# A third tile home and two more value homes in layer 1 of a two-layer decoder step

## Chip, cores and metric

The kernel runs on one core of a Trainium2 chip. The metric is the device time of one execution in microseconds (us); the kernel before has a median of 2697.13 us over 3 runs.

## The reference

One inference step of a two-layer decoder for a prompt of 512 rows and 8 sample sequences of 4 tokens each, so R = 544 rows of 1024 features, all in float32. Layer 0 is sliding-window attention beside a Mamba-2 scan, then an MLP. Layer 1, which the change touches, is this (cut):

```
h = rmsnorm(x) ; q, k, v = split(h @ odd_w_in)      # 3 groups x 16 heads x 64, each of q, k and v
for g, (window, dilation) in enumerate(((128, 1), (512, 4), (2048, 16))):
    prompt: each row attends to 129 keys at stride `dilation`, with ALiBi
    sample: 4 new tokens of 8 sequences attend to the cached keys and values
            cache_dil{g}_k / _v (8 sequences, 128 / 512 / 2048 rows, 16 heads x 64)
out = sum over g of o_g, weighted by the softmax denominators of the groups
x = x + out @ odd_w_out ; x = x + squared_relu_mlp(rmsnorm(x))
```

The updated caches are outputs too.

## The kernel before, in words

Products in float32 are made of three TensorE (PE) products of rounded halves: high by high, low weight by high x, high weight by low x. So each weight tile is loaded by SP into `w_raw`, ScalarE (ACT) copies its high half into `w_hi` (L1328), and VectorE (DVE) subtracts that to make `w_lo` (L2000 or L2004, `split_odd`). All three have two slots of 8 KB in each partition.

**Tiles and slots.** Layer 1's projections are 40 such tiles (`ODD`, 1 MB each): in each of four quarters (`qd`, four heads of each group) nine tiles of q, k and v, and in the second to the fourth an output tile of the quarter before; the last output tile is tile 39. The tiles 0 to 38 take two slots z each, of eight parts; `odd_group` runs a tile's 96 matmuls of 128x272 (L2795) and calls `beside(z, part)` after each part, which puts the other work of PE there by tables: prompt scores and turns (`PIECE`), small sample steps (`SMALL_AT`), and `times_unit` (`UNITS_AT`). Slots 78 to 88 hold such work alone, and tile 39 follows. PSUM has two halves for the projections: before chunk n of a tile, PE waits until DVE has drained the chunk two before (`drained`, count `chunk0(i) + n - 1`). DVE does that in `drain` (L2051 to L2055) in its own written order.

**Items.** The sample queries by the cached keys are 96 items. SP loads each one in two transfers, `uq` (L955, the query's rows repeated over partitions) and `uk` (L960), both in two buffers; POOL multiplies them (L2894), and DVE sums (`item_out`, L2093). An item of slot z + 1 is loaded in SP's slot z. Its `uq` waits for the sum of the item two before, its `uk` for that item's product.

**Values.** The sample probabilities by the cached values are 160 units, 40 for each quarter. SP loads a unit (`load_v`, L974) into one of the homes `v_raw`; ACT makes its high half (L1350), DVE its low half (L2167), and PE multiplies (L2757). The homes form a ring (`RING`): three homes in the first three quarters, eleven in the last. A unit's load stands in SP's order where the unit that held its home is used (`LOAD_AT`), and waits until that one has been multiplied (`v_mm`). The orders of the halves and of PE's uses (`SPLIT_AT`, `UNIT_AT`) don't depend on the ring.

**SP's order.** SP is one queue, in order: for each slot z, first the weight tile `z // 2 + 2` if z is even (`load_odd`, L947, waits `w_lo_done`: both halves of tile i - 2 are made), then the value loads and the items of slot z + 1, in the two groups of this loop:

```
for z in range(N_TAIL):
    if z % 2 == 0 and z // 2 + 2 < len(ODD):
        load_odd(z // 2 + 2)
    items = ITEM_AT.get(z + 1, ())
    for units, keys in (((0, 1), items[:1]), ((2,), items[1:])):
```

Once in each quarter DVE also makes the factors by which the three groups are merged (`factors_diff`, 16 small copies L2121).

Of the kernel before, what the change touches and what calls it, by code (L numbers as in the profile page):

```python
# [271 lines left out]

UNITS = [(0, 0), (1, 0), (1, 2), (2, 0), (2, 2)]
N_UNITS = len(UNITS) * NB
N_RING = (3, 3, 3, 11)


def sample_units():
# [29 lines left out]
RING, USES, LOAD_AT, _n = {}, {}, {}, {}  # L308
for _u in range(4 * N_UNITS):
    _qd, _x = _u // N_UNITS, _u % N_UNITS  # L310
    RING[_u] = _u % 3 if _qd < 3 else _x % N_RING[3]
    _n[RING[_u]] = _n.get(RING[_u], 0) + 1
    USES[_u] = _n[RING[_u]]
    _s, _p = UNIT_AT[_u - N_RING[_qd]] if _x >= N_RING[_qd] else (SLOT0[_qd] + 19, 0)
    LOAD_AT.setdefault((_s, ("early", "mid", "late").index(when(_p))), []).append(_u)
# [35 lines left out]
def build(nc, a, o, scratch):  # L351

    ctx = ExitStack()
    with ctx:
# [13 lines left out]
        B0 = pos  # L368
        b_hi = at("b_hi", pos, [P, KC, R], F32R); pos += KC * ROW
        b_lo = at("b_lo", pos, [P, KC, R], F32R); pos += KC * ROW  # L370
        w_raw = at("w_raw", pos, [P, 2, KC, GW]); pos += 2 * KC * GW * 4
        w_hi = at("w_hi", pos, [P, 2, KC, GW], F32R); pos += 2 * KC * GW * 4
        w_lo = at("w_lo", pos, [P, 2, KC, GW], F32R); pos += 2 * KC * GW * 4
        norm_w = at("norm_w", pos, [P, 5, KC]); pos += 5 * KC * 4
        rstd = at("rstd", pos, [P, R]); pos += ROW
        S0 = pos
# [149 lines left out]
        for n in range(8):  # L526
            v_raw.append(at(f"v_raw{3 + n}", A0 + 4096 * n, [P, 2, 2, 2 * P]))
            vs.append(at(f"vs{3 + n}", A0 + 4096 * n, [P, 2, 2, 2 * P], F32R))
        q = pos
        consts = over_a("consts", [P, N_CONSTS])  # L530
        sink = over_a("sink", [P, 16])
# [57 lines left out]
        t_mm = sem("t_mm")  # L589
        t_done = sem("t_done")  # L590
        pv_mm = sem("pv_mm")
        sink_mm = sem("sink_mm")
        sink_set = sem("sink_set")
        z_in = sem("z_in")
        z_silu = sem("z_silu")
# [19 lines left out]
        so_hi = sem("so_hi")  # L615
        so_rdy = sem("so_rdy")
        c1_in = sem("c1_in")
        c1_done = sem("c1_done")
        s1_mm = sem("s1_mm")
        nm1_done = sem("nm1_done")  # L620
        p1_done = sem("p1_done")
# [13 lines left out]
        smx_neg = sem("smx_neg")  # L635
        smx_exp = sem("smx_exp")
        smx_done = sem("smx_done")
        v_in = [sem(f"v_in{n}") for n in range(11)]
        v_hi = sem("v_hi")
        v_lo = sem("v_lo")  # L640
        v_mm = sem("v_mm")
# [108 lines left out]
        def pad_all(K):  # L750
            return p_all[:, K % 2].rearrange("p j (h l t) -> p j h l t", h=4, l=2)

        def out1_view(t, sl):

            return t[:, sl].rearrange("p (k q) f -> p k (q f)", k=2)

        k1, v1 = o["k1"], o["v1"]

# [4 lines left out]
        def _(sp):  # L763
# [172 lines left out]
            def load_odd(i):  # L936
                kind, g, qd = ODD[i]
                G = G0["odd"] + i
                sp.wait_ge(w_lo_done, G - 1)
                if kind == "o":  # L940
                    src = a["odd_w_out"].rearrange("(c p) f -> p c f", p=P)[:, 2 * qd:2 * qd + 2]
                    dst = out1_view(w_raw, G % 2)
                else:
                    f0 = 3072 * "qkv".index(kind) + 1024 * g + 256 * qd
                    src = a["odd_w_in"].rearrange("(c p) f -> p c f", p=P)[:, :, f0:f0 + GW]
                    dst = w_raw[:, G % 2]
                sp.dma_start(dst, src).then_inc(w_loaded[G % 2], 16)  # L947

            def load_item(n, qd, g, b):
# [12 lines left out]
            def load_v(U):  # L962

                qd, b, (g, t) = U // 40, U // 5 % 8, UNITS[U % 5]
                cols = slice(256 * qd, 256 * qd + 256)
                if U % 40 >= N_RING[qd]:
                    sp.wait_ge(v_mm, U - N_RING[qd] + 1)
                elif RING[U] < 3:
                    wait(sp, v_mm, 40 * qd)
                else:  # L970
                    sp.wait_ge(mm_done, chunk0(ENTRY["o", 0, 2]))
                n = 2 if g else 1
                src = a[f"dil{g}_v"][b].rearrange("(i r) f -> i r f", r=DIL[g])[:, t:t + n, cols]
                sp.dma_start(v_raw[RING[U]][:, 0:n, 1], src).then_inc(v_in[RING[U]], 16)  # L974
# [3 lines left out]
# [5 lines that stand above are left out]
                    for turn in units:  # L983
                        for U in LOAD_AT.get((z, turn), ()):
                            load_v(U)
                    for n, qd, g, b in keys:
                        load_item(n, qd, g, b)
            mlp_loads(1)
            for h in range(4):
                sp.wait_ge(y_out, 2 * h + 2)  # L990
# [5 lines left out]
        def _(act):  # L996
# [325 lines left out]
            def split_odd(i):  # L1322

                G = G0["odd"] + i + 1
                act.wait_ge(w_loaded[G % 2], 16 * (G // 2 + 1))
                act.wait_ge(mm_done, chunk0(i))
                scale = HEAD_DIM ** -0.5 if i + 1 < len(ODD) and ODD[i + 1][0] == "q" else 1.0
                nc.scalar.activation(w_hi[:, G % 2], w_raw[:, G % 2], ACT.Copy, scale=scale).then_inc(w_hi_done, 1)  # L1328

            def exp1(p):  # L1330

# [128 lines left out]
        def _(dve):  # L1460
# [128 lines left out]
            def sinks():  # L1589

                nc.vector.tensor_scalar(sink_d[:], ident[0:16, 0:16], c_at["sink"], None, ALU.mult).then_inc(sink_set, 1)
                dve.wait_ge(sink_mm, 1)
                st.link(nc.vector.tensor_copy(sink[:], mp[:, 3, 0:16]))
                nc.vector.tensor_scalar(nsink[:], sink[:], -1.0, None, ALU.mult)
                for h in range(4):
                    rows = slice(NS * h, NS * h + NS)
                    z = nc.vector.tensor_copy(sink_r[rows], sink[rows].rearrange("p (b h) -> p b h", h=4)[:, :, h])
                st.link(z)
                nc.vector.tensor_scalar(nsink_r[:], sink_r[:], -1.0, None, ALU.mult).then_inc(sink_set, 1)
# [389 lines left out]
            dve.wait_ge(c1_in, 16 * 17)  # L1989
            nc.vector.tensor_scalar(dists[:, 0], dists[:, 0], 4.0, None, ALU.mult)  # L1990
            nc.vector.tensor_scalar(sdist[:, P:2 * P], sdist[:, P:2 * P], 4.0, None, ALU.mult)
            nc.vector.tensor_scalar(sdist[:, 2 * P:3 * P], sdist[:, 2 * P:3 * P], 16.0, None, ALU.mult).then_inc(c1_done, 1)
            dve.wait_ge(c1_done, 1)

            def split_odd(i):

                G = G0["odd"] + i + 1
                dve.wait_ge(w_hi_done, G + 1)
                if i + 1 < len(ODD) and ODD[i + 1][0] == "q":
                    nc.vector.scalar_tensor_tensor(out=w_lo[:, G % 2], in0=w_raw[:, G % 2], scalar=HEAD_DIM ** -0.5,  # L2000
                                                   in1=w_hi[:, G % 2].bitcast(F32), op0=ALU.mult,
                                                   op1=ALU.subtract).then_inc(w_lo_done, 1)
                    return
                nc.vector.tensor_tensor(w_lo[:, G % 2], w_raw[:, G % 2], w_hi[:, G % 2].bitcast(F32),  # L2004
                                        ALU.subtract).then_inc(w_lo_done, 1)

            def drain(i, c):
# [237 lines left out]
        def _(pe):  # L2245
# [159 lines left out]
            for z in range(N_PROJ):  # L2405
# [5 lines left out]
                for part in range(8):  # L2411
                    for j, (w, x) in enumerate(((w_hi, a_hi), (w_lo, a_hi), (w_hi, a_lo))):
                        for h in range(2):
                            m = nc.tensor.matmul(gp[:, c, h, 0:HALF], w[:, G % 2, part, c * P:(c + 1) * P],  # L2414
                                                 x[:, part, h * HALF:(h + 1) * HALF], start=part == 0 and j == 0,
                                                 stop=part == 7 and j == 2)
                    if part == 7:
                        m.then_inc(mm_done, 1)
                    if (z, part) == (0, 0):
                        dt_turned()  # L2420
                    if (z, part) == (0, 5):
                        dt_sums()
                    if (z, part) == (1, 7):
                        pe.wait_ge(dt_parts, 4)
                        pe.wait_ge(sink_set, 1)
                        nc.tensor.matmul(mp[:, 3, 0:16], ones[0:16, :], sink_d[:], start=True, stop=True).then_inc(sink_mm, 1)
                    if (z, part) == (2, 7):
                        pe.wait_ge(sink_set, 2)
                    for what, T, i in SSD_PE.get(8 * z + part, ()):
                        if what == "rows":  # L2430
                            rows_of(T)
                        elif what == "y":
                            y_of(T, i)
                        elif what == "c_h":
                            c_times_h(T, i)
                        elif what == "y_s":
                            y_of_sample(T)
                        else:
                            state_of(T, i)
# [334 lines left out]
            def odd_group(i):  # L2774
# [2 lines left out]
                G = G0["odd"] + i  # L2777
                sl = G % 2
                pe.wait_ge(w_lo_done, G + 1)
                hi, lo = (out1_view(w_hi, sl), out1_view(w_lo, sl)) if kind == "o" else (w_hi[:, sl], w_lo[:, sl])  # L2780
                for c in range(2):
                    for part in range(8):
                        if kind == "o":
# [255 lines left out]
```

## Time and profile before

| | |
|---|---|
| median of 3 runs | 2697.13 us (2691.34 to 2697.24) |
| profiled execution, its span | 2683.5 us |
| runs' median less that span | 13.6 us |
| PE busy | 2356.8 us (88%) |
| DVE busy | 1540.5 us (57%) |
| ACT busy | 815.1 us (30%) |
| POOL busy | 430.1 us (16%) |
| mean HBM traffic | 259 GB/s |
| layer 1's projections and attention | from about 1298 to 2283 us of the span |

The profile is one execution; its span runs from the first to the last record. Busy times are of one engine each and overlap. The stages are told apart by the lines that run in them; layer 1's part begins with the first matmul of L2795.

### The profile page before, as it was taken

To read this page: it belongs to the slowest core of one execution; us is meant where nothing else is said; L and a number is where in the kernel's file an instruction comes from. 1 tells how busy PE (TensorE), PEld (TensorE's weight loads), DVE (VectorE), ACT (ScalarE), POOL (GpSimd) and SP (SyncE) were. 2 spreads that over 40 slices of the span, in tenths; PEclk is the share of its full clock that TensorE was granted. 3 is DMA by queue.
4 is the path that set the end of the run, shared out by engine and by line. 5 is a ranking of instruction groups with operands and counts; after the bars stand their busy time and mean duration, and the time that the engine had idled before them with its cause. 6 is when DMAs were issued, how large, how long until landed. Compare 5 with 4: busy or idle time off the path is not lost.

```text
span 2683.5 us, 41975 instructions
## 1 busy us (share of the span) xinstructions
PE 2356.8 (88%) x17196; PEld 2160.2 (80%) x17196; DVE 1540.5 (57%) x2269; ACT 815.1 (30%) x1610; POOL 430.1 (16%) x289
## 2 busy tenths in 40 slices
PE   4988888777989999999988978978888885999997
PEld 4986766566778999999988867877877763999997
DVE  4785666565654634435555776576476656543444
ACT  3332323335333312213223432433333343212221
POOL 1000322211111100000153243133223401000000
PEclk9998898887999999999999999988899977999999
DMA  4125556552323677787576576367447732777775
GB/s 148 63 78 188 204 201 234 195 181 68 121 90 126 228 266 266 250 274 257 172 241 215 189 236 232 115 205 245 142 159 247 247 91 81 267 250 267 263 253 186
DMA packets 283994, 519.33 MB, mean 194 GB/s; under 512 B 19152, under 2 KB 255040, under 8 KB 279872
## 3 DMA queue, kind: packets, MB, share of 16 engines
q1 hardware_dynamic: 272528, 324.45, 38.1%
q10 hardware_dynamic: 5888, 177.91, 18.3%
q0 software_dynamic: 5440, 15.08, 1.7%
q8 instruction: 93, 1.52, 0.2%
q14 instruction: 45, 0.37, 0.0%
HBM read 483.76 MB, written 210.80 MB: 259 GB/s over the span
## 4 chain that ended last, share of the span: by engine, by line
PE 57%; DVE 15%; issue 9%; DMA 7%; ACT 6%; POOL 3%; SPq 1%; ACTq 0%; DVEq 0%; POOLq 0%
PE gp L2273 30%; PE gp L2795 7%; DMA uk<-in_dil_k 5%; PE gp L2414 5%; PE gp L2590 4%; POOL uq L2894 2%; DVE vs L2167 2%; DVE cacc L1573 2%; DVE sc_t L2093 2%; PE mp L2682 1%; ACT w_hi L1328 1%; PE mp L2369 1%; PE mp L2757 1%; ACT w_hi L1005 1%; ACT e L1342 1%
## 5 line engine op out<-in xcount | busy, mean ns | idle before, releaser
L2273 PE MATMUL gp<-a_hi,w_hi 128*128 128x272 f32 x1456 | 303.6, 290 | 13.6 <-DVE cin L1562 12.5
L2273 PE MATMUL gp<-a_lo,w_hi 128*128 128x272 f32 x1456 | 302.0, 289 | 0.0
L2273 PE MATMUL gp<-a_hi,w_lo 128*128 128x272 f32 x1456 | 301.0, 288 | 0.0
L2894 POOL TENSOR_TENSOR uq<-uq,uk 128x1024 f32<-128x1024 f32 x96 | 245.4, 2557 | 318.9 <-DMA uk<-in_dil_k 318.8
L2795 PE MATMUL gp<-a_hi,w_hi 128*128 128x272 f32 x1152 | 259.4, 308 | 0.0
L2795 PE MATMUL gp<-a_hi,w_lo 128*128 128x272 f32 x1152 | 246.2, 296 | 0.0
L2795 PE MATMUL gp<-a_lo,w_hi 128*128 128x272 f32 x1152 | 245.7, 296 | 0.0
L2273 PEld LDWEIGHTS gp<-a_hi,w_hi 128*128 128x128 f32 x1456 | 230.0, 189 | 16.4 <-DVE cin L1562 14.2
L2273 PEld LDWEIGHTS gp<-a_hi,w_lo 128*128 128x128 f32 x1456 | 229.7, 189 | 0.0
L2273 PEld LDWEIGHTS gp<-a_lo,w_hi 128*128 128x128 f32 x1456 | 228.0, 189 | 0.0
L2795 PEld LDWEIGHTS gp<-a_hi,w_hi 128*128 128x128 f32 x1152 | 196.1, 198 | 22.6 <-issue 4.5
L2273 PE MATMUL gp<-b_lo,w_hi 128*128 128x272 f32 x1024 | 212.0, 288 | 0.0
L2273 PE MATMUL gp<-b_hi,w_hi 128*128 128x272 f32 x1024 | 211.7, 288 | 0.0
L2273 PE MATMUL gp<-b_hi,w_lo 128*128 128x272 f32 x1024 | 211.1, 288 | 0.0
L2167 DVE TENSOR_TENSOR vs<-v_raw,vs 128x512 fp32r<-128x512 f32 (+1 forms) x160 | 142.4, 907 | 91.7 <-ACT vs L1350 90.6
L1302 ACT ACTIVATE w_hi<-w_raw 128x2048 fp32r<-128x2048 f32 x63 | 120.2, 1908 | 230.3 <-PE gp L2273 230.3
L2795 PEld LDWEIGHTS gp<-a_hi,w_lo 128*128 128x128 f32 x1152 | 189.5, 197 | 0.0
L2795 PEld LDWEIGHTS gp<-a_lo,w_hi 128*128 128x128 f32 x1152 | 188.4, 197 | 0.0
L1785 DVE TENSOR_TENSOR x_t<-x_t,gp 128x544 f32<-128x544 f32 x88 | 63.3, 720 | 208.5 <-PE gp L2273 186.9
L1952 DVE TENSOR_TENSOR w_lo<-w_raw,w_hi 128x2048 fp32r<-128x2048 f32 x62 | 142.1, 2292 | 66.7 <-ACT w_hi L1302 66.2
L2093 DVE TENSOR_REDUCE sc_t<-uq 128x16 f32<-128x1024 f32 x96 | 115.4, 1214 | 89.4 <-POOL uq L2894 89.4
L2273 PEld LDWEIGHTS gp<-b_hi,w_hi 128*128 128x128 f32 x1024 | 161.0, 188 | 0.0
(383 smaller groups left out, 4567.7 us busy)
## 6 DMA issues: line engine op xcount, KB each, us to landing
out_dil_ks<-in_dil_k ACTq DMA_DIRECT2D x32, 2044.0 KB
out_dil_vs<-in_dil_v ACTq DMA_DIRECT2D x32, 2044.0 KB
uq<-tmp_rows SPq DMA_DIRECT2D x96, 512.0 KB, 4.6
w_raw<-in_odd_w_in SPq DMA_DIRECT2D x36, 1024.0 KB, 8.2
w_raw<-in_w_up SPq DMA_DIRECT2D x32, 1024.0 KB, 7.9
w_raw<-in_w_down SPq DMA_DIRECT2D x32, 1024.0 KB, 8.0
uk<-in_dil_k SPq DMA_DIRECT2D x64, 512.0 KB, 6.4
v_raw<-in_dil_v SPq DMA_DIRECT2D x128, 256.0 KB, 3.5
```

The source lines that it names most:

```text
L1005: nc.scalar.activation(w_hi[:, s1], w_raw[:, s1], ACT.Copy, scale=scale).then_inc(w_hi_done, 1)
L1302: nc.scalar.activation(w_hi[:, s1], w_raw[:, s1], ACT.Copy, scale=scale).then_inc(w_hi_done, 1)
L1573: ins = nc.vector.scalar_tensor_tensor(out=cacc[:, c, 0:COUT], in0=cin[:, c, j:j + COUT], scalar=wb[:, 0, j:j + 1], in1=cacc[:, c, 0:COUT] ...
L1785: nc.vector.tensor_tensor(xc, xc, gp[:, n % 2, :, 0:HALF], ALU.add).then_inc(drained, 1)
L1952: nc.vector.tensor_tensor(w_lo[:, s1], w_raw[:, s1], w_hi[:, s1].bitcast(F32), ALU.subtract).then_inc(w_lo_done, 1)
L2093: nc.vector.tensor_reduce(sc_t[:, g].rearrange("p (h n) -> p h n", n=NS)[:, :, b * NT:(b + 1) * NT].rearrange("p h t -> p t h"), uq[:, n % ...
L2167: nc.vector.tensor_tensor(t[:, 0:n, 1], v_raw[RING[U]][:, 0:n, 1], t[:, 0:n, 0].bitcast(F32), ALU.subtract).then_inc(v_lo, 1)
L2273: m = nc.tensor.matmul(gp[:, c, h, 0:HALF], w[:, sl, k, c * P:(c + 1) * P], x[:, k, h * HALF:(h + 1) * HALF], start=n < 2, stop=n >= 46)
L2414: m = nc.tensor.matmul(gp[:, c, h, 0:HALF], w[:, G % 2, part, c * P:(c + 1) * P], x[:, part, h * HALF:(h + 1) * HALF], start=part == 0 and ...
L2590: m = nc.tensor.matmul(gp[:, c, h, 0:HALF], w[:, G % 2, part, c * P:(c + 1) * P], x[:, h * HALF:(h + 1) * HALF], start=part == 0 and j == ...
L2795: m = nc.tensor.matmul(gp[:, gc, h, 0:HALF], w[:, k, n * P:(n + 1) * P], x[:, k, h * HALF:(h + 1) * HALF], start=k == 0 and j == 0, stop=k ...
L2894: nc.gpsimd.tensor_tensor(uq[:, n % 2], uq[:, n % 2], k, ALU.mult).then_inc(item_mul, 1)
```

## The change

The low halves of the tiles 1 to 38 are written in place of the raw tile, so a tile needs one slot besides its high half. These tiles go round three slots: `w_raw[:, 1]`, `w_raw[:, 0]` and what was `w_lo[:, 0]` (under the names `w_raw_lo` and `w_third` for its types). Tiles 0 and 39 keep raw and low apart. A slot is free only when PE has finished with the tile, so `load_odd(i)` for i of 3 and more no longer waits for the halves (`w_lo_done`) but for matmuls: that tile i - 3 is finished; for tile 39, whose slot `w_raw[:, 1]` holds the low half of tile 37, that tile 37 is finished. The 8 KB of the former `w_lo[:, 1]` become the homes 11 and 12, and the rings of the first three quarters are of five. Two semaphores are saved by letting others count their events.

```diff
-N_RING = (3, 3, 3, 11)
+N_RING = (5, 5, 5, 11)
...
-    RING[_u] = _u % 3 if _qd < 3 else _x % N_RING[3]
+    RING[_u] = (0, 1, 2, 11, 12)[_u % 5] if _qd < 3 else _x % N_RING[3]
...
+        for n in range(2):
+            v_raw.append(at(f"v_raw{11 + n}", V1 + 4096 * n, [P, 2, 2, 2 * P]))
+            vs.append(at(f"vs{11 + n}", V1 + 4096 * n, [P, 2, 2, 2 * P], F32R))
...
+        def odd_raw(i):
+
+            if 0 < i < len(ODD) - 1:
+                return (w_raw[:, 1], w_raw[:, 0], w_third[:])[(i - 1) % 3]
+            return w_raw[:, i % 2]
+
+        def odd_lo(i):
+
+            if 0 < i < len(ODD) - 1:
+                return (w_raw_lo[:, 1], w_raw_lo[:, 0], w_lo[:, 0])[(i - 1) % 3]
+            return w_lo[:, i % 2]
...
             def load_odd(i):
                 kind, g, qd = ODD[i]
                 G = G0["odd"] + i
-                sp.wait_ge(w_lo_done, G - 1)
+                if i < 3:
+                    sp.wait_ge(w_lo_done, G - 1)
+                else:
+                    sp.wait_ge(mm_done, chunk0(i - 2 if i < len(ODD) - 1 else i - 1))
+                    sp.wait_ge(w_loaded[G % 2], 16 * (G // 2))
...
-                elif RING[U] < 3:
+                elif not 3 <= RING[U] < 11:
                     wait(sp, v_mm, 40 * qd)
+                    if qd == 0:
+                        sp.wait_ge(mm_done, chunk0(0))
...
+            sp.wait_ge(mm_done, chunk0(len(ODD) - 1))
             mlp_loads(1)
...
-                nc.vector.tensor_tensor(w_lo[:, G % 2], w_raw[:, G % 2], w_hi[:, G % 2].bitcast(F32),
+                nc.vector.tensor_tensor(odd_lo(i + 1), odd_raw(i + 1), w_hi[:, G % 2].bitcast(F32),
                                         ALU.subtract).then_inc(w_lo_done, 1)
```

In the changed file `load_odd` issues at L968, `uq` at L976, `uk` at L981 and `load_v` at L997.

**SP, at the load of tile 39** (`w_raw<-in_odd_w_out`). The two items behind it are those of slot 75, the third is that of slot 76. Before, and then with the change:

```order
L955 DMA uq<-tmp_rows 128x1024 [waits item_done,row_stored]
L960 DMA uk<-in_dil_k 128x4x256 [waits item_mul]
L947 DMA w_raw<-in_odd_w_out 128x2x1024 [waits w_lo_done]
L955 DMA uq<-tmp_rows 128x1024 [waits item_done,row_stored]
L960 DMA uk<-in_dil_k 128x4x256 [waits item_mul]
```

```order
L976 DMA uq<-tmp_rows 128x1024 [waits item_done,row_stored]
L981 DMA uk<-in_dil_k 128x4x256 [waits item_mul]
L968 DMA w_raw<-in_odd_w_out 128x2x1024 [waits w_loaded1,mm_done]
L976 DMA uq<-tmp_rows 128x1024 [waits item_done,row_stored]
L981 DMA uk<-in_dil_k 128x4x256 [waits item_mul]
```

The place of the tile's load in the queue is the same; what it waits for is another, and here `mm_done` stands for the end of tile 37.

**SP, at the first values of the first quarter.** `v_raw` with its number is the home. Before, and then with the change:

```order
L974 DMA v_raw0_132<-in_dil0_v 128x256
L974 DMA v_raw1_150<-in_dil1_v 128x2x256
L974 DMA v_raw2_165<-in_dil1_v 128x2x256
L947 DMA w_raw_54<-in_odd_w_in 128x8x256 [waits w_lo_done]
L955 DMA uq_148<-tmp_rows1 128x1024 [waits item_done,row_stored]
```

```order
L997 DMA v_raw0_134<-in_dil0_v 128x256 [waits mm_done]
L997 DMA v_raw1_152<-in_dil1_v 128x2x256 [waits mm_done]
L997 DMA v_raw2_167<-in_dil1_v 128x2x256 [waits mm_done]
L997 DMA v_raw11_188<-in_dil2_v 128x2x256 [waits mm_done]
L997 DMA v_raw12_190<-in_dil2_v 128x2x256 [waits mm_done]
L968 DMA w_third_58<-in_odd_w_in 128x8x256 [waits w_loaded0,mm_done]
```

Five units are loaded ahead in place of three, and every later unit of the first three quarters stands two units earlier in the queue.

**DVE, in slots 75 and 76 of the kernel before** (its order there is not changed; `v_st` is the drain of tile 37's two chunks):

```order
L2075 SCALAR_TENSOR_TENSOR e_134<-dists,slope_145,mp 128x384 [waits s1_mm]
L2078 TENSOR_REDUCE st_137<-e_134 128x1 [waits dves]
L2079 TENSOR_REDUCE st_137<-e_134 128x1
L2093 TENSOR_REDUCE sc_t<-uq 128x4x4 [waits item_mul] x2
L2051 TENSOR_TENSOR v_st<-gp,rstd 128x17x4x4 [waits small_mm,mm_done]
L2053 TENSOR_TENSOR v_st<-gp,rstd 128x15x4x4
L2055 TENSOR_TENSOR v_st<-gp,rstd 128x32
```

The sums of the two items loaded behind tile 39 stand ahead of the drain of tile 37's second chunk.

## Rows read from the trace of the kernel before

**Rows 1.** The page: span, busy times, and the chain that ended last
```profile
span 2683.5 us, 41975 instructions
...
PE 2356.8 (88%) x17196; PEld 2160.2 (80%) x17196; DVE 1540.5 (57%) x2269; ACT 815.1 (30%) x1610; POOL 430.1 (16%) x289
...
PE 57%; DVE 15%; issue 9%; DMA 7%; ACT 6%; POOL 3%; SPq 1%; ACTq 0%; DVEq 0%; POOLq 0%
```

**Rows 2.** Busy time by stretch: PE, PEld, DVE, ACT, POOL, PE clock, DMA share, GB/s
```profile
1485.00:1640.00 155.00, 133.50 (x960) 118.89 (x959) 113.79 (x182) 57.99 (x136) 57.57 (x26) 0.98 0.72 234
```

**Rows 3.** Waits, 1485 to 2115 us: total, times, longest
```profile
ACT vs L1350 <- DMA v_raw<-in_dil_v: 64.9, 26, 5.5
PE mp L2757 <- DVE vs L2167: 58.8, 31, 7.3
```

**Rows 4.** Waits of the SP queue, 1290 to 2290 us
```profile
SPq L974 <- PE mp L2757: 340.1, 122, 35.7
...
SPq L974 <- PE gp L2795: 2.6, 2, 2.1
```

**Rows 5.** Timeline, four of PE's 31 waits for values (brackets: idle before, releaser)
```profile
1551.48 1.02 PE L2757 MATMUL mp<-vs,p_pad 128*32 128x512 f32 x2 [3.92 <-DVE vs L2167]
...
1634.31 0.66 PE L2757 MATMUL mp<-vs,p_pad 128*32 128x512 f32 x2 [0.98 <-DVE vs L2167]
...
1766.49 0.61 PE L2757 MATMUL mp<-vs,p_all 128*32 128x512 f32 x1 [6.87 <-DVE vs L2167]
...
2006.56 0.61 PE L2757 MATMUL mp<-vs,p_all 128*32 128x512 f32 x1 [7.31 <-DVE vs L2167]
```

**Rows 6.** Timeline of DVE and ACT ahead of two of those waits
```profile
1758.29 6.52 DVE L2121 COPY bx<-st 32x8 f32<-32x8 f32 x16
...
1632.23 0.63 ACT L1350 ACTIVATE vs<-v_raw 128x512 fp32r<-128x512 f32 x1 [1.77 <-DMA v_raw<-in_dil_v]
```

**Rows 7.** Timeline of ACT: the high halves of two of the first tiles
```profile
1312.41 1.92 ACT L1328 ACTIVATE w_hi<-w_raw 128x2048 fp32r<-128x2048 f32 x1 [11.12 <-PE gp L2795]
...
1324.66 1.92 ACT L1328 ACTIVATE w_hi<-w_raw 128x2048 fp32r<-128x2048 f32 x1 [5.71 <-PE gp L2795]
```

**Rows 8.** Timeline of SP, slots 74 to 76
```profile
2115.49 0.51 SPq L947 DMA_DIRECT2D w_raw<-in_odd_w_out  x1
...
2116.55 1.15 SPq L960 DMA_DIRECT2D uk<-in_dil_k  x1
...
2136.91 0.37 SPq L974 DMA_DIRECT2D v_raw<-in_dil_v  x1
```

**Rows 9.** Landing of the transfers of L947, then L960, 1298 to 2160 us
```profile
DMA to landing us min/median/max: 4.7/8.6/11.2
...
DMA to landing us min/median/max: 3.7/5.9/12.2
```

**Rows 10.** Timeline of POOL, DVE and PE at the end of tile 37
```profile
2122.24 4.01 POOL L2894 TENSOR_TENSOR uq<-uq,uk 128x1024 f32<-128x1024 f32 x1 [4.52 <-DMA uk<-in_dil_k]
2128.78 2.36 POOL L2894 TENSOR_TENSOR uq<-uq,uk 128x1024 f32<-128x1024 f32 x1 [2.53 <-DMA uk<-in_dil_k]
...
2136.09 1.22 DVE L2093 TENSOR_REDUCE sc_t<-uq 128x16 f32<-128x1024 f32 x1 [3.70 <-POOL uq L2894]
2137.22 0.63 DVE L2051 TENSOR_TENSOR v_st<-gp,rstd 128x272 f32<-128x272 f32 x1
...
2138.08 0.22 DVE L2055 TENSOR_TENSOR v_st<-gp,rstd 128x32 f32<-128x32 f32 x1
...
2140.14 0.41 PE L2795 MATMUL gp<-b_hi,w_hi 128*128 128x272 f32 x2
```

**Rows 11.** Busy time by stretch behind PE's longest wait (columns as in rows 2)
```profile
2008.00:2010.00 2.00, 2.00 (x10) 1.79 (x9) 1.93 (x6) 0.00 (x0) 0.00 (x0) 0.50 0.48 131
...
2012.00:2016.00 4.00, 4.00 (x31) 3.81 (x30) 3.88 (x14) 2.49 (x4) 0.00 (x0) 0.95 0.81 198
```

More of the change, by code:

```diff
@@ L370, in build @@
         b_lo = at("b_lo", pos, [P, KC, R], F32R); pos += KC * ROW
-        w_raw = at("w_raw", pos, [P, 2, KC, GW]); pos += 2 * KC * GW * 4
+        w_raw = at("w_raw", pos, [P, 2, KC, GW])
+        w_raw_lo = at("w_raw_lo", pos, [P, 2, KC, GW], F32R); pos += 2 * KC * GW * 4
         w_hi = at("w_hi", pos, [P, 2, KC, GW], F32R); pos += 2 * KC * GW * 4
-        w_lo = at("w_lo", pos, [P, 2, KC, GW], F32R); pos += 2 * KC * GW * 4
+        w_lo = at("w_lo", pos, [P, 2, KC, GW], F32R)
+        w_third = at("w_third", pos, [P, KC, GW])
+        V1 = pos + KC * GW * 4
+        pos += 2 * KC * GW * 4
         norm_w = at("norm_w", pos, [P, 5, KC]); pos += 5 * KC * 4
@@ L591, in build @@
         pv_mm = sem("pv_mm")
-        sink_mm = sem("sink_mm")
         sink_set = sem("sink_set")
@@ L617, in build @@
         c1_in = sem("c1_in")
-        c1_done = sem("c1_done")
         s1_mm = sem("s1_mm")
@@ L637, in build @@
         smx_done = sem("smx_done")
-        v_in = [sem(f"v_in{n}") for n in range(11)]
+        v_in = [sem(f"v_in{n}") for n in range(13)]
         v_hi = sem("v_hi")
@@ L751, in pad_all, with out1_view @@
             return p_all[:, K % 2].rearrange("p j (h l t) -> p j h l t", h=4, l=2)
-        def out1_view(t, sl):
-            return t[:, sl].rearrange("p (k q) f -> p k (q f)", k=2)
+        def out1_view(t):
+            return t.rearrange("p (k q) f -> p k (q f)", k=2)
+        def odd_raw(i):
[6 more added lines that the diff above has]
+            return w_lo[:, i % 2]
         k1, v1 = o["k1"], o["v1"]
@@ L938, in load_odd @@
                 G = G0["odd"] + i
-                sp.wait_ge(w_lo_done, G - 1)
+                if i < 3:
[3 more added lines that the diff above has]
+                    sp.wait_ge(w_loaded[G % 2], 16 * (G // 2))
                 if kind == "o":
                     src = a["odd_w_out"].rearrange("(c p) f -> p c f", p=P)[:, 2 * qd:2 * qd + 2]
-                    dst = out1_view(w_raw, G % 2)
+                    dst = out1_view(odd_raw(i))
                 else:
@@ L945, in load_odd @@
                     src = a["odd_w_in"].rearrange("(c p) f -> p c f", p=P)[:, :, f0:f0 + GW]
-                    dst = w_raw[:, G % 2]
+                    dst = odd_raw(i)
                 sp.dma_start(dst, src).then_inc(w_loaded[G % 2], 16)
@@ L1327, in split_odd @@
                 scale = HEAD_DIM ** -0.5 if i + 1 < len(ODD) and ODD[i + 1][0] == "q" else 1.0
-                nc.scalar.activation(w_hi[:, G % 2], w_raw[:, G % 2], ACT.Copy, scale=scale).then_inc(w_hi_done, 1)
+                nc.scalar.activation(w_hi[:, G % 2], odd_raw(i + 1), ACT.Copy, scale=scale).then_inc(w_hi_done, 1)
             def exp1(p):
@@ L1591, in sinks @@
                 nc.vector.tensor_scalar(sink_d[:], ident[0:16, 0:16], c_at["sink"], None, ALU.mult).then_inc(sink_set, 1)
-                dve.wait_ge(sink_mm, 1)
+                dve.wait_ge(dt_rows, 3)
                 st.link(nc.vector.tensor_copy(sink[:], mp[:, 3, 0:16]))
@@ L1991, in _ @@
             nc.vector.tensor_scalar(sdist[:, P:2 * P], sdist[:, P:2 * P], 4.0, None, ALU.mult)
-            nc.vector.tensor_scalar(sdist[:, 2 * P:3 * P], sdist[:, 2 * P:3 * P], 16.0, None, ALU.mult).then_inc(c1_done, 1)
-            dve.wait_ge(c1_done, 1)
+            st.link(nc.vector.tensor_scalar(sdist[:, 2 * P:3 * P], sdist[:, 2 * P:3 * P], 16.0, None, ALU.mult))
             def split_odd(i):
@@ L1999, in split_odd @@
                 if i + 1 < len(ODD) and ODD[i + 1][0] == "q":
-                    nc.vector.scalar_tensor_tensor(out=w_lo[:, G % 2], in0=w_raw[:, G % 2], scalar=HEAD_DIM ** -0.5,
+                    nc.vector.scalar_tensor_tensor(out=odd_lo(i + 1), in0=odd_raw(i + 1), scalar=HEAD_DIM ** -0.5,
                                                    in1=w_hi[:, G % 2].bitcast(F32), op0=ALU.mult,
@@ L2425, in _ @@
                         pe.wait_ge(sink_set, 1)
-                        nc.tensor.matmul(mp[:, 3, 0:16], ones[0:16, :], sink_d[:], start=True, stop=True).then_inc(sink_mm, 1)
+                        nc.tensor.matmul(mp[:, 3, 0:16], ones[0:16, :], sink_d[:], start=True, stop=True).then_inc(dt_rows, 1)
                     if (z, part) == (2, 7):
@@ L2779, in odd_group @@
                 pe.wait_ge(w_lo_done, G + 1)
-                hi, lo = (out1_view(w_hi, sl), out1_view(w_lo, sl)) if kind == "o" else (w_hi[:, sl], w_lo[:, sl])
+                hi, lo = w_hi[:, sl], odd_lo(i)
+                if kind == "o":
+                    hi, lo = out1_view(hi), out1_view(lo)
                 for c in range(2):
```

## The prediction, blind

> **What bounds the kernel now.** I read the page first, for the engines and the chain that ended last; then busy time by stretch, to find the stages of layer 1 where PE idles; then the waits of those stages by engine; then SP's own waits, since the change alters only what SP waits for and which homes it fills; and last the timelines at single places. PE is busy 2356.8 of 2683.5 us and the chain is PE for 57% [rows 1]: time moves only where PE waits. In a stretch of layer 1 with cached values PE is busy 133.5 of 155 us, ACT 57.99 and DVE 113.79 [rows 2], so ACT has room, DVE little. PE's wait there is for the low halves of values: 58.8 us over 31 waits between 1485 and 2115 us, while ACT waits 64.9 us in 26 waits for values to land [rows 3]. The sum is made on the profiled span of 2683.5 us; the median of the runs is 2697.1, so 13.6 us go on top. What a measurement of this kernel can tell from no change is about 0.3%, 8 us: 2689.0 to 2705.2 us counts as the same.
>
> **Part one, the rings of five.** SP waits 340.1 us in 122 waits for PE's product of an earlier value [rows 4]. It is one queue in order: whatever the ring's depth, it stands at PE's place, and the items between the value loads stay behind the same uses of PE. Reading SP's order of both kernels, the last use awaited ahead of an item is the same for the items in the middle of each of the three quarters, and only the last six of a quarter see one two units earlier. So the items come no sooner; only the values land earlier, and of PE's waits only those go that hang on a landing. Of PE's four waits shown [rows 5], 3.92, 6.87 and 7.31 us (18.1 together) stand behind the copies of `factors_diff`, 6.52 us of DVE [rows 6], behind which DVE's low halves queue: those stay. Only the one of 0.98 us follows a landing: ACT's high half at 1632.23 waited 1.77 us for it [rows 6]. That is 0.98 of 19.1 us, 5%; taken for all 58.8 it is 3.0 us. The ends: 1 us, the one seen; and 58.8 - 18.1 = 40.7 us, all but the three that have another cause. I take **-3**, nearest to what the single waits show. Two more homes cost no instruction: 160 loads, halves and products before and after.
>
> **Part two, the low half in place.** The same ACT and DVE instructions of the same sizes run; DVE writes over its own input, with no other engine's work in the way. Nothing, and the low halves are waited for as before. The load of tile i may now start only when tile i - 2 starts. Its high half is wanted when tile i - 1 starts. The shortest tiles, at the start of the phase, take 1324.66 - 1312.41 = 12.25 us [rows 7], and a tile lands 8.6 us (median) to 11.2 us (most) after its issue [rows 9]: covered, with 1.05 us to spare at the worst, so 0. Later tiles are longer. If that cover were gone, ACT and then PE would stand for what is missing (a rival below). The two semaphores that now count for others, and the waits ahead of the MLP's loads, are met long before: 0.
>
> **Part three, the last tile.** This is where I see the price. Before, SP issues the load of tile 39 at 2115.49, then the first item of slot 75 with its `uk` at 2116.55 [rows 8]. Now the tile's load waits until tile 37 is finished. A value load of the kernel before waits for just that event, as the one wait of L974 for L2795 [rows 4], and is issued at 2136.91 [rows 8]. So SP stands for 21.4 us, and behind it in its queue stand the two items of slot 75 and the one of slot 76. DVE, in order, sums the two items of slot 75 before it drains tile 37's second chunk, as the piece of its order shows; and PE needs that drain for tile 38's second chunk, which it starts at 2140.14 [rows 10]. Tile 37's own matmuls need none of it, so it ends on time. Then, step by step:
> - tile 39's load 2136.91; the first item's `uk` 1.06 us later, as before (2116.55 - 2115.49): 2137.97
> - its landing: before, behind the same tile, POOL began at 2128.78 on it, 12.2 us after the issue, which is also the largest landing of L960 [rows 9, 10]: 2150.2
> - POOL's product 2.36 [rows 10], 2152.6, and the second item's, 2154.9
> - DVE's sum of it 1.22 and the drain 2137.22 to 2138.30, 1.1 [rows 10]: 2157.2
> - PE stands 2157.2 - 2140.1 = **17.1 us**.
>
> The ends: with the median landing of 5.9 us in place of 12.2 it is 17.1 - 6.3 = 10.8 us; with one more least landing of 3.7 us behind the first for the second item, and POOL's slow product of 4.01 us, 2138.97 + 12.2 + 3.7 + 4.01 + 1.22 + 1.08 = 2161.2, so 21.0 us. I keep 12.2, as it was measured for this very order of tile and item. By the Trainium skill, "SBUF — State Buffer", section "The DMA setup-cost knee (why "@ 1 MiB" ≠ asymptote)", a transfer costs about 2 us plus its bytes at 436 GB/s: for the tile and two items, 3 MiB, that is an estimate of 9.2 us, and the stall would be about 4 us shorter. The trace disagrees: for 1 MB it has a median of 8.6 us [rows 9], where that rule gives 4.4.
>
> The third item is ready some 6 us after the second (products stood 2128.78 - 2122.24 = 6.5 us apart [rows 10]), and its sum stands behind tile 38's output chunks: hidden. The value loads behind it are of the last quarter, wanted from slot 80 on: hidden too. What the halt does to the clock: after PE's wait of 7.31 us [rows 5] the granted clock was 0.50 in the three stretches from 2006 to 2012 us, with 10 matmuls in 2 us, and 0.95 in the next [rows 11]. That is 5.8 us at half rate, so **+2.9**; I take the same behind a halt of 17 us. Ends 0 and 2.9.
>
> **Sum.** -3.0 + 0 + 17.1 + 2.9 = +17.0. Span 2683.5 + 17.0 = 2700.5; with 13.6 on top, **2714 us**, 0.6% slower. This case's own range is +8 (10.8 + 0 - 3) to +23 (21.0 + 2.9 - 1): 2705 to 2720.
>
> **Rivals.**
> 1. *The rings pay, and it is faster.* The place is PE's 31 waits for values. If ACT's waits of 64.9 us for landings are what feeds them, all goes that is not `factors_diff`: -40.7 + 20.0 = -20.7, span 2662.8, time **2676**. It decides from 28 us on (20.0 and the 8 of the bound). For it: ACT's waits for landings are about as long as PE's. Against it: ACT is busy 57.99 of 155 us, so its idle time is mostly spare, and one wait of four seen hangs on a landing. The Trainium skill, "Trainium Kernel Development and Optimization", section "Best Practices", asks for double-buffering so that DMA overlaps with compute, which speaks for this side. By that rule deeper rings would give the 2676. The rows of single waits bear it out in 5% of the time. Chance 0.10.
> 2. *The new wait is hidden.* DVE's order or the drain has slack that I don't see, or items land at once: only -3 stays, **2694**, the same. Against it: DVE's order is fixed, and its drain at 2137.22 ran directly behind the sum at 2136.09 [rows 10]. Chance 0.13.
> 3. *Other tiles land late too.* The first tiles have 12.25 us and the worst landing is 11.2. If one more least landing (3.7) lies ahead of them, three of these short tiles are late by 11.2 + 3.7 - 12.25 = 2.65 us each, 8 together: +25, **2722**. For it: later loads now meet five value loads in place of three. Against: 8.6 is the median. Chance 0.10.
>
> My own case keeps 0.67. That the change does not do what it says is excluded by SP's order, which shows the homes and the new waits.
>
> **How the numbers follow.** The predicted time is my case's, 2714. Of its 0.67 I give 0.06 to a ring that pays half of what it can, which ends within the bound. Faster is 0.10; the same 0.13 + 0.06 = 0.19; slower 0.61 + 0.10 = 0.71. The range reaches down to the hidden wait with a little of the ring's gain, 2692, and up past the third rival with landings at their worst, 2726. The first rival and the outer edges of the others are left out, about 0.2.
>
> **What would show it.** Right: SP's load of tile 39 issued near 2137 less what the ring gave, the `uk` behind it a microsecond later; POOL idle until about 13 us after; PE's first matmul of tile 38's second chunk behind a wait of 11 to 21 us for DVE's L2051 group; the granted clock at 0.50 behind it; PE's waits for values between 1485 and 2115 still above 50 us, with those behind the `factors_diff` copies unchanged; ACT's waits for landings well below 64.9. Wrong: PE's waits for values down by 20 us or more (rival 1); no gap of PE at tile 38 (rival 2); ACT's L1328 waiting for DMA at several tiles (rival 3).

## The result: slower by 0.56%

The changed kernel takes 2710.4 us (median of 6 runs, 2705.27 to 2718.3), the kernel before 2695.3 us (6 runs); the ratio is 1.0056, 95% interval [1.0037, 1.0076], so +15 us (10 to 20). The forecast was 2714 us, 0.6% slower. The ratios below leave out one execution in a slower state (2778.8 us, of the kernel with the copies on ACT).

The page of the changed kernel, its first lines and the chain, against [rows 1]:

```profile
span 2712.0 us, 42012 instructions
...
PE 2373.1 (88%) x17196; PEld 2173.4 (80%) x17196; DVE 1551.8 (57%) x2269; ACT 811.4 (30%) x1610; POOL 429.9 (16%) x289
...
PE 59%; DVE 17%; issue 8%; ACT 6%; DMA 6%; POOL 3%; SPq 1%; ACTq 0%; DVEq 0%; POOLq 0%
```

The work is the same and PE no less busy. The span is 28.5 us over the span of the execution profiled before. From the first matmul of tile 38 to the first of tile 39 it was 111.7 us (2137.9 to 2249.6) and is 125.7 (2152.8 to 2278.6): 14 us at one place. The rest is spread: 7.2 us before layer 1 begins, 7.5 in the tiles 10 to 37 (on these see below, at the rings of three). The medians, 15 us apart, keep the 14.

The waits between 1485 and 2115 us, against [rows 3]:

```profile
DVE vs L2190 <- ACT vs L1374: 72.6, 44, 3.1
...
PE mp L2780 <- DVE vs L2190: 58.9, 27, 7.4
...
ACT vs L1374 <- ACT row L1411: 1.9, 5, 0.4
```

The row of ACT waiting for values to land, 64.9 us in 26 waits before, is gone. PE's waits for values are 58.9 us, before 58.8. Five homes bring each value in time, and PE has nothing of it.

SP's waits between 1290 and 2310 us, against [rows 4], and its timeline at the last tile, against [rows 8]:

```profile
SPq L997 <- PE mp L2780: 313.5, 114, 34.4
...
SPq L968 <- PE gp L2820: 150.7, 12, 23.1
```

```profile
2151.89 0.37 SPq L968 DMA_DIRECT2D w_raw<-in_odd_w_out  x1
2152.35 0.42 SPq L976 DMA_DIRECT2D uq<-tmp_rows  x1
2152.82 0.43 SPq L981 DMA_DIRECT2D uk<-in_dil_k  x1
```

The tile's load was held until tile 37 was finished, and the `uk` of the first item came 0.93 us behind it. Its last transfer before the halt was issued at 2130.82, so SP stood for some 21 us. What followed from it, on POOL, then DVE, then PE, against [rows 10]:

```profile
2160.27 2.34 POOL L2919 TENSOR_TENSOR uq<-uq,uk 128x1024 f32<-128x1024 f32 x1 [21.42 <-DMA uk<-in_dil_k]
2162.99 2.34 POOL L2919 TENSOR_TENSOR uq<-uq,uk 128x1024 f32<-128x1024 f32 x1 [0.38 <-DMA uk<-in_dil_k]
```

```profile
2162.64 1.22 DVE L2116 TENSOR_REDUCE sc_t<-uq 128x16 f32<-128x1024 f32 x1 [17.87 <-POOL uq L2919]
2165.36 1.22 DVE L2116 TENSOR_REDUCE sc_t<-uq 128x16 f32<-128x1024 f32 x1 [1.50 <-POOL uq L2919]
2166.50 0.61 DVE L2074 TENSOR_TENSOR v_st<-gp,rstd 128x272 f32<-128x272 f32 x1
```

```profile
2167.59 0.82 PE L2820 MATMUL gp<-b_hi,w_hi 128*128 128x272 f32 x2 [12.30 <-DVE v_st L2078]
```

Read downwards this is the chain of the forecast: POOL idle 21.42 us for an item, DVE idle 17.87 us for POOL, two sums, the drain, and PE released after 12.30 us. Behind the halt, by stretch (columns as in [rows 11]):

```profile
2167.60:2169.60 2.00, 2.00 (x9) 2.00 (x10) 1.89 (x3) 0.67 (x3) 0.00 (x0) 0.50 1.00 318
2169.60:2171.60 2.00, 2.00 (x32) 1.68 (x32) 0.72 (x1) 2.00 (x3) 1.64 (x1) 0.54 1.09 374
2171.60:2173.60 2.00, 2.00 (x19) 2.00 (x18) 0.56 (x1) 0.35 (x2) 0.75 (x1) 1.00 1.09 375
```

The clock was at 1.2 GHz for nearly 4 us and then at 2.4: 2.0 x 0.50 + 2.0 x 0.46 = 1.9 us lost. 12.3 + 1.9 = 14.2 us, the length that tile 38 gained.

### The profile page after: what moved, and what is told of

It reads as the page before. It is cut to its first block, busy times and chain, and to the rows that moved or that the text cites. A ratio compares the mean times of both kernels' runs of the same rounds, so it can differ in the third digit from the quotient of the medians.

```text
span 2712.0 us, 42012 instructions
## 1 busy us (share of the span) xinstructions
PE 2373.1 (88%) x17196; PEld 2173.4 (80%) x17196; DVE 1551.8 (57%) x2269; ACT 811.4 (30%) x1610; POOL 429.9 (16%) x289
## 4 chain that ended last, share of the span: by engine, by line
PE 59%; DVE 17%; issue 8%; ACT 6%; DMA 6%; POOL 3%; SPq 1%; ACTq 0%; DVEq 0%; POOLq 0%
PE gp L2296 30%; PE gp L2820 8%; DMA uk<-in_dil_k 5%; PE gp L2437 5%; PE gp L2613 4%; DVE vs L2190 2%; DVE cacc L1597 2%; DVE sc_t L2116 2%; POOL uq L2919 2%; ACT w_hi L1352 1%; PE mp L2780 1%; PE mp L2705 1%; PE mp L2392 1%; ACT w_hi L1029 1%; ACT e L1366 1%
## 5 line engine op out<-in xcount | busy, mean ns | idle before, releaser
L2296 PE MATMUL gp<-a_hi,w_hi 128*128 128x272 f32 x1456 | 305.8, 292 | 12.0 <-DVE cin L1586 10.9
L2296 PE MATMUL gp<-a_hi,w_lo 128*128 128x272 f32 x1456 | 303.1, 290 | 0.0
L2820 PE MATMUL gp<-a_hi,w_hi 128*128 128x272 f32 x1152 | 263.1, 311 | 1.1 <-DVE v_st L2049 1.1
L2296 PEld LDWEIGHTS gp<-a_hi,w_lo 128*128 128x128 f32 x1456 | 231.4, 190 | 0.0
L2820 PEld LDWEIGHTS gp<-a_hi,w_hi 128*128 128x128 f32 x1152 | 199.9, 202 | 25.1 <-issue 5.9
L2820 PE MATMUL gp<-a_hi,w_raw_lo 128*128 128x272 f32 x768 | 166.3, 299 | 0.0
L2296 PEld LDWEIGHTS gp<-b_hi,w_lo 128*128 128x128 f32 x1024 | 161.0, 189 | 0.0
```

What stands on the lines that cost most here:

```text
L2296: m = nc.tensor.matmul(gp[:, c, h, 0:HALF], w[:, sl, k, c * P:(c + 1) * P], x[:, k, h * HALF:(h + 1) * HALF], start=n < 2, stop=n >= 46)
L2820: m = nc.tensor.matmul(gp[:, gc, h, 0:HALF], w[:, k, n * P:(n + 1) * P], x[:, k, h * HALF:(h + 1) * HALF], start=k == 0 and j == 0, stop=k ...
```

## The experiments

All ratios are to the kernel before. Theory A: the wait at tile 39 is the whole loss. Theory B: the tiles or the rings cost as well.

**The tile's home changed back to the rule of the others.** Tile 39 goes to the third home, free since tile 36; one line of `odd_raw` and the wait differ from the changed kernel:

```diff
-            if 0 < i < len(ODD) - 1:
+            if 0 < i < len(ODD):
                 return (w_raw[:, 1], w_raw[:, 0], w_third[:])[(i - 1) % 3]
...
-                    sp.wait_ge(mm_done, chunk0(i - 2 if i < len(ODD) - 1 else i - 1))
+                    sp.wait_ge(mm_done, chunk0(i - 2))
```

> The changed kernel, but tile 39 goes into the third home too, which tile 36 left, so its load waits as all others do, for the start of tile 37. Theory A (the wait at tile 39 is the whole loss): PE's wait of 12.3 us for L2078 at tile 38 is gone, SP issues the tile's load at the start of tile 37, and the time is 14 to 15 us under the changed kernel: within 3 us of the kernel before, ratio 0.999 to 1.001. Theory B (the rest of the change costs too: the tiles 13 to 26 of the changed kernel's profile stood 12 us further behind than at tile 12): ratio 1.003 or more.

Measured: 2695.4 us (12 runs), 1.0011 [0.9991, 1.0031]. PE's waits between 2100 and 2200 us no longer hold L2078. Tile 38 took 111.7 us again. Theory A as to the place; the interval leaves room for a few us besides.

**The wait alone, in the kernel before.**

```diff
                 sp.wait_ge(w_lo_done, G - 1)
+                if i == len(ODD) - 1:
+                    sp.wait_ge(mm_done, chunk0(i - 1))
```

> The kernel before with one wait added: the load of tile 39 waits until tile 37 is finished, as in the changed kernel. Theory A: all of the loss with it, +12 to +17 us, ratio 1.0045 to 1.0065, PE's wait for the drain of tile 37's second chunk 11 to 17 us. Theory B: less than the changed kernel, +8 us or so.

Measured: 2707.4 us (7 runs), 1.0060 [1.0034, 1.0086]. As much as the whole change costs, with no other part of it present; the interval leaves some us for the rest here too. PE's longest wait there:

```profile
PE gp L2797 <- DVE v_st L2057: 12.6, 1, 12.6
```

**Rings of three, with the late tile and without it.** In the first kernel `N_RING` and `RING` are as before and the rest as changed; the second has tile 39 in the third home too.

> The changed kernel with rings of three homes. If the rings of five give 3 us, as the prediction put it, this is 3 us slower than the changed kernel: ratio 1.0065. If they give nothing: 1.0055. If they cost (Theory B by way of the rings): under 1.003.

> Tile 39 in the third home as in e1_last_tile_third, and rings of three: only the tiles' part of the change, without its late load. Theory A: the kernel before, 0.9995 to 1.0005, and e1_last_tile_third is 0 to 3 us faster. Theory B by way of the tiles: 1.003 or more.

Measured: 1.0056 [1.0033, 1.0079] (2705.3 us, 7 runs) and 0.9993 [0.9971, 1.0015] (2690.5 us, 12 runs). So no cost of the tiles in place, without the late load, can be told from nothing, and the rings of five give nothing: against their twins with three, the late pair has the ratios 1.0056 and 1.0056, and the pair with tile 39 in the third home 1.0011 and 0.9993 (2695.4 and 2690.5 us, 12 runs each). The waits of the second, 1485 to 2115 us:

```profile
ACT vs L1374 <- DMA v_raw<-in_dil_v: 65.3, 25, 5.1
...
PE mp L2780 <- DVE vs L2190: 56.5, 28, 7.4
```

With three homes ACT waits 65.3 us for landings and PE 56.5 for values; with five (the changed kernel) none and 58.9. ACT's waits are spare time.

Whether five homes cost something stays open. The tiles 11 to 37 took 648.0 to 650.3 us in the profiles of the four kernels with three homes up to here (649.0 in the kernel before) and 650.7 to 658.9 in those of the five kernels with five homes and DVE's order unchanged (656.5 in the changed kernel, 62.0 us of it PE's waits for values in place of 58.8). It is the place of the 7.5 us named above. But each is a single execution, the late pair's ratios are equal, and with the merge factors moved (below) it is the other way round: 655.5 us with five, 659.0 with three.

**Rings of two, in the kernel before.** `N_RING = (2, 2, 2, 11)` and `_u % 2`.

> The kernel before with rings of two homes in the first three quarters. It tells where the depth begins to matter. If three homes already cover the landings, as the prediction had it, two do not: ACT's waits for landings grow well over 65 us and PE's waits for values with them, ratio 1.005 to 1.02. If the depth never matters: 1.000.

Measured: 2756.1 us (5 runs), 1.0224 [1.0201, 1.0247], 60 us slower, a little beyond what was expected. The depth matters between two and three homes, and nothing is gained from three to five. In this kernel the tiles 11 to 37 run from 1494.8 to 2205.4 us: its waits there, its busy times, and behind them those of the kernel before for the same tiles (1488.9 to 2137.9, where its waits are those of [rows 3]; columns as in [rows 2]):

```profile
ACT vs L1350 <- DMA v_raw<-in_dil_v: 184.6, 72, 9.0
...
PE mp L2757 <- DVE vs L2167: 83.9, 45, 5.1
```

```profile
1494.80:2205.40 710.60, 583.08 (x3933) 525.37 (x3932) 424.88 (x670) 224.27 (x507) 207.53 (x100) 0.89 0.56 186
```

```profile
1488.90:2137.90 649.00, 553.28 (x3934) 501.91 (x3933) 433.42 (x669) 219.77 (x507) 209.77 (x100) 0.93 0.63 204
```

The same matmuls took 61.6 us longer: 31.8 us is idle time ((710.6 - 583.1) - (649.0 - 553.3)), 25.1 of it waits for values (83.9 in place of 58.8), and 29.8 is that PE was busy longer at a mean clock of 0.89 in place of 0.93. Not all of the 29.8 can be put down to the idle time: in the profiles of the other kernels here the same matmuls keep PE busy for 553.3 to 565.7 us, so at least 17 us lie beyond that scatter.

**The load behind the items.** The same wait for tile 37, but the load of tile 39 stands behind the items of the slots 75 and 76, and no longer ahead of them:

```diff
+                if z == N_SLOTS - 3:
+                    load_odd(len(ODD) - 1)
```

> The changed kernel, with the same wait for tile 37 at tile 39's load, but the load stands in SP's queue behind the items of slots 75 and 76 (and behind those of slot 77's turn). The prediction's chain goes by way of these items: then PE's wait for L2078 at tile 38 is gone. The tile lands some 5 us later than ACT reaches it, which may cost PE 0 to 5 us at a turn. Ratio 1.000 to 1.003. If the loss came from the late tile itself and not from the items behind it: 1.005 as before.

Measured: 2696.3 us (12 runs), 1.0012 [0.9996, 1.0029]. The wait for the drain is gone, although the tile is still loaded only when tile 37 is finished; ACT waits 1.13 us for it, and PE has no wait of its own there:

```profile
2146.35 1.91 ACT L1354 ACTIVATE w_hi<-w_raw 128x2048 fp32r<-128x2048 f32 x1 [1.13 <-DMA w_raw<-in_odd_w_out]
```

So the loss went by way of the items queued behind the load, not by ACT's wait for the tile.

**What lies ahead of the item.** The forecast took 12.2 us for the item's landing; it was 2160.27 - 2152.82 = 7.45. Two kernels change only what is loaded ahead of it after the halt. In the first, SP waits for tile 37, loads the two items, then the tile; in the second a further load of the same tile, into the idle third home, goes ahead of the tile's (it feeds nothing).

> The changed kernel with the order behind its last wait turned round: SP still stands until tile 37 is finished, then loads the two items of slot 75 and only then tile 39. It prices the tile's own share of the halt. In the changed kernel the first item landed 7.45 us after its uk was issued, behind 1 MB of the tile, and PE stood 12.3 us. Without the tile ahead both are 1.5 to 3 us shorter if the transfers share the engines: landing 5 us, PE's wait 9 to 10.5 us. If landings don't depend on what is ahead: 12.3 us again.

> The changed kernel with one more 1 MB load of the same tile, into the idle third home, ahead of tile 39's. The prediction took 12.2 us for the landing, from a place where the queue was not empty; after the halt it is. With 1 MB more in front the landing is 2 to 3 us later than 7.45, so 9.5 to 10.5 us, and PE's wait 14.3 to 15.5 us.

The `uk` issue and POOL's start on that item, in the first:

```profile
2149.51 0.43 SPq L981 DMA_DIRECT2D uk<-in_dil_k  x1
...
2155.27 2.34 POOL L2923 TENSOR_TENSOR uq<-uq,uk 128x1024 f32<-128x1024 f32 x1 [18.32 <-DMA uk<-in_dil_k]
```

and in the second:

```profile
2153.32 0.65 SPq L983 DMA_DIRECT2D uk<-in_dil_k  x1
...
2162.78 2.34 POOL L2922 TENSOR_TENSOR uq<-uq,uk 128x1024 f32<-128x1024 f32 x1 [23.54 <-DMA uk<-in_dil_k]
```

| ahead of the items | landing | PE's wait for the drain |
|---|---|---|
| nothing | 5.76 us | 10.5 us |
| 1 MB (the changed kernel) | 7.45 us | 12.3 us |
| 2 MB | 9.46 us | 14.8 us |

In all three the halt comes first, and by then almost nothing else is under way. The changed kernel in the 10.8 us ahead of the tile's load, and behind it the kernel before in the 14 us in which its item took 12.2 (the last two columns are the DMA share and GB/s):

```profile
2141.00:2151.80 10.80, 9.12 (x62) 8.96 (x62) 3.74 (x9) 2.01 (x7) 0.00 (x0) 0.84 0.01 3
```

```profile
2115.00:2129.00 14.00, 10.41 (x83) 9.60 (x82) 8.01 (x13) 3.98 (x8) 4.97 (x3) 0.98 0.80 270
```

Some 1.85 us for each MB ahead. Most of PE's wait is the late issue itself; the tile adds about 2 us of it. Landings and waits are within what was expected or at its edge. Each ran once (2710.4 and 2717.8 us, beside 2687.1 of the kernel before), so only the waits of their profiles are used.

**The copies of the merge factors.** PE's longest waits for values stand behind DVE's copies [rows 5, 6]. In the next two kernels the factors stand behind the early halves of the values in DVE's and ACT's order, with rings of five and of three (tile 39 in the third home in both):

```diff
-                if z - 27 in SLOT0:
-                    factors_diff(SLOT0.index(z - 27))
                 for U in SPLIT_AT.get((z, "early"), ()):
                     split_v(U)
+                if z - 27 in SLOT0:
+                    factors_diff(SLOT0.index(z - 27))
```

> Rings of five and tile 39 in the third home, as in e1_last_tile_third, and in DVE's and ACT's order the merge factors stand behind the low and high halves of the slot's early values, not ahead of them. If PE's longest waits for values (3.9, 6.9, 7.3 us) hang on DVE's copies and not on landings, they go: PE's waits for values fall from 63 to about 45 us, and the time from the ratio 1.0011 to about 0.995. If they hang on landings or on the ring, nothing changes.

> The same with rings of three. If the rings still give nothing once the copies are out of the way, this equals e5_factors_later within 0.2%, and ACT waits 60 us or so for values to land without PE feeling it. If the copies had hidden what the rings give, e5_factors_later is faster by 3 us and more.

Measured: 1.0028 [1.0015, 1.0041] and 1.0029 [1.0011, 1.0047] (12 runs each): the expected gain did not come, both are slower than the kernel before, with 1 outside their intervals, and again five homes equal three. Why they are slower stays open. On PE of the first, at the place of the second quarter:

```profile
1772.58 0.39 PE L2780 MATMUL mp<-vs,p_all 128*32 128x512 f32 x1 [0.86 <-DVE vs L2190]
...
1787.38 1.06 PE L2780 MATMUL mp<-vs,p_pad 128*32 128x512 f32 x2 [9.74 <-DVE vs L2190]
```

and what DVE did ahead of the latter:

```profile
1781.67 4.93 DVE L2167 COPY fbx<-fs 32x4 f32<-32x4 f32 x16
1786.63 0.69 DVE L2190 TENSOR_TENSOR vs<-v_raw,vs 128x512 fp32r<-128x512 f32 x1
```

Over the whole stretch PE's waits for values are what they were, 59.4 us against 59.2 in e1_last_tile_third (1485 to 2115 us; the expectation's 63 counts to 2200). The wait of 7.4 us at the first value is 0.86, and 15 us later there is one of 9.74, behind the copies of `factors_out` and DVE's items. PE ran ahead of DVE and met it at the next value.

**The copies on ACT.** Rings of three, and all 32 copies of a quarter are ACT's; DVE waits for them with two semaphores.

```diff
+                    for t in range(4):
+                        for r in range(4):
+                            m = nc.scalar.activation(bx[32 * r:32 * r + 32, :, :, t], B[32 * t:32 * t + 32, :, :, r], ACT.Copy)
+                    m.then_inc(f_in, 1)
```

> Rings of three and tile 39 in the third home (e4_third_rings_three), and the 32 small copies of the merge factors of each quarter are taken from DVE to ACT, ACT's before the early values' high halves and at the slot's end, DVE's differences behind the early low halves. In e5_factors_later the wait that was removed came back one tile later (7.8 and 1.1 us became 1.6 and 9.7), behind DVE's second 16 copies and sums. If DVE's work in these two slots is what PE waits for, some 11 us less of it in each quarter takes both waits down: PE's waits for values fall from 63 to 45 us, ratio 0.993 to 0.996. If the waits are bound otherwise (by the values' landing, or by POOL's items), they stay at 60 us, ratio 0.999 to 1.003.

Measured: 2693.6 us (12 runs), 0.9988 [0.9971, 1.0006]. PE's waits for values between 1485 and 2115 us:

```profile
PE mp L2788 <- DVE vs L2198: 51.1, 31, 5.5
```

51.1 in place of 56.5 us (counted to 2200 us, as the expectation does, 58.4 in place of 63.3): the longest is 5.5 us in place of 7.4, but there are more of them. The first expectation failed: less work on DVE gave 5 us of waits, not 18. The second, waits of 60 us and a ratio from 0.999, is nearly met, and the time is not told apart from the kernel before. In the tiles 11 to 37 PE idled 87.6 us here in place of 95.7 in the kernel before, but was busy 563.3 us in place of 553.3 with the same matmuls, so single profiles don't show so small a gain. What binds these waits in full stays open; no version here beats the kernel before beyond its uncertainty.

## Why the prediction was right, and where it was off

- *The place and the chain* were right: a halt of 21 us on SP (forecast 21.4), the items of slot 75 behind it, DVE's sums ahead of the drain, PE at tile 38's second chunk. The wait alone makes a loss of this size (1.0060), and the load moved behind the items takes it away (1.0012, its interval from 0.9996 to 1.0029).
- *The landing* was the term mis-sized: 12.2 us forecast, 7.45 measured, and this is all of the difference between the 17.1 us forecast and the 12.3 of PE's wait (4.75 of 4.8). The step that missed was to keep a duration from the same order of tile and item [rows 9, 10]. But before, other transfers were in flight around it (270 GB/s); the halt itself had emptied the queue (3 GB/s), which the forecast did not take into account. The rule quoted there from the Trainium skill, "SBUF — State Buffer", section "The DMA setup-cost knee (why "@ 1 MiB" ≠ asymptote)", was set aside because of the median landing of the trace; by it the wait would have been some 4 us shorter, 13. The trace agrees with the length of the wait, 12.3, and not with the landing: in place of the 9.2 us for the tile and both items it has 2162.99 - 2151.89 = 11.1. The two come together because POOL had multiplied the first item before the second was there, where that estimate puts both products behind the last landing.
- *The clock* cost 1.9 us in place of 2.9: nearly 4 us at half rate after 12.3 us of idle time, where [rows 11] had 5.8 after 7.31.
- *The rings* were forecast at -3 us (ends -1 to -40.7). ACT's waits for landings went to nothing, more than "well below 64.9", and PE's stayed (58.8 and 58.9; 62.0 when the same tiles are counted). No kernel with five homes was faster than its twin with three, so -3 had nothing behind it in the measurement; 0 was nearer, and a cost of some us is open.
- *The tiles in place* were forecast at 0: 0.9993 [0.9971, 1.0015] for this part alone.
- *The first rival* fell as the forecast weighed it: what ACT gains from values that land earlier does not reach PE. Its upper end, 40.7 us, took all waits that `factors_diff` did not cause for landings. And the statement that 18.1 us hang on the copies was too simple: with the copies behind the values, or off DVE, other waits take their place.
- *The second and the third rival* (the wait hidden; other tiles late) did not come: ACT's L1352 has no wait for a transfer among its waits between 1298 and 2115 us.

The sum came out 2714 for 2710.4, and that it is so near is in part luck: the landing and the clock were put 4.8 and 1.0 us too high, and the gain of 3 us that the rings did not give took half of that back. With three more runs the median of the kernel before is also 1.8 us lower than the one the forecast was added to (2697.1).

## What to carry to other kernels

When a buffer is given a later release, look at what is queued behind its load on the issuing engine, and then at what stands behind that on the engines that consume in order: here a tile that PE needed only some 110 us later stopped it by way of two small items. Give the wait a place in the queue where nothing urgent is behind it, or the tile a home that is free by then. And before deepening a ring, look whether anyone beyond the loader's direct consumer waits for it: ACT's 65 us were spare, and the first home too few cost 60 us while the two too many gave nothing.

## What the runs showed of the hardware

- Landings depend on what is ahead: 5.76, 7.45 and 9.46 us for the same item with 0, 1 and 2 MB issued ahead of it behind a halt (3 GB/s before it), and 12.2 in a busy queue (270 GB/s) [rows 9, 10].
- Idle time in small pieces came with slower matmuls: 31.8 us more idle and 29.8 us more busy with rings of two, at a mean clock of 0.89 in place of 0.93. One piece of 12.3 us cost 1.9.
- DVE's low halves, 0.68 us each alone, took 4.43 us for two while POOL ran, in the kernel with the copies on ACT:

```profile
1779.70 4.43 DVE L2198 TENSOR_TENSOR vs<-v_raw,vs 128x512 fp32r<-128x512 f32 x2 [3.21 <-ACT vs L1376]
```

```profile
1778.89 2.35 POOL L2927 TENSOR_TENSOR uq<-uq,uk 128x1024 f32<-128x1024 f32 x1 [7.57 <-DMA uk<-in_dil_k]
1781.20 2.39 POOL L2936 TENSOR_TENSOR o_q<-o_q,fs 128x1024 f32<-128x1024 f32 x1
```

The Trainium skill, "GPSIMD Engine Reference", section "1. Specifications", has GpSimd share its SBUF interfaces with VectorE for instructions with two SBUF inputs; the trace agrees, with 4.43 us for 1.4; the pair ended at 1784.13, just behind the POOL product that ran from 1781.20 to 1783.59. In the kernel before, 63 of the 96 low halves of this shape ran beside no POOL product and took 0.67 to 0.69 us each; the other 33 took up to 2.87, 33.6 us more in sum. It is one candidate for what binds PE's waits for values; it was not tried by itself.
